# Two buffers for head squares, three high parts moved into the first stick-breaking head, new beginnings of both attentions and a new mixer end, in a one-core fp32 transformer program

## The chip, the cores and the metric

The program runs on one core of a Trainium2 chip, which has TensorE (PE), VectorE (DVE), ScalarE (ACT), GpSimd (POOL), and SyncE (SP), whose queue issues the loads. The metric is the device time in microseconds (us), lower is better. The input x has 512 rows of 1024 numbers; everything is float32.

## The reference

Two blocks follow each other. The first has two layers, an mLSTM and short-convolution mixer and then a grouped-query attention, each with an MLP. The second has one layer with three branches, a cross-attention to a memory, and a gated FFN.

```python
def attention_mixer(hc, hx, ...):                # first attention: 16 query heads, 4 key heads of 64
    qx = apply_axial_rope(rms_norm(heads(px[..., :nq], ATT_HEADS), q_g), cos, sin)
    kx = apply_axial_rope(rms_norm(...), cos, sin)
    k_all = concat([kc, kx]); v_all = concat([vc, vx])     # 256 context + 512 latent rows
    return gqa_attend(qx, k_all, v_all) @ w_out

def stick_breaking_attention(q, k, v):           # 8 heads of 64, queries in 4 blocks of 128
    log_1mb = where(mask, log_sigmoid(-z), 0.0)            # z = q k^T / 8
    later = cumsum(log_1mb, reverse=True) - log_1mb
    return where(mask, exp(log_sigmoid(z) + later), 0.0) @ v

def s5_ssm(u, ...):                               # ends in a gated linear unit
    ya, yb = split(y @ glu_w, 2)
    return ya * sigmoid(yb)

mixed = concat([rms_norm(o_sb), rms_norm(o_conv), rms_norm(o_ssm)])
x = x + mixed @ w_out
q = rms_norm((hx @ wq).reshape(..., 4, 256), q_g)         # cross-attention, 4 heads of 256
x = x + softmax(q k^T / 16) v @ wo                         # 256 rows of memory
```

## The kernel before

Activations lie transposed, channels on the partitions. The weights are 307 tiles of 128 x 1024 numbers, used once each and in one order. SP loads a tile into `RAW` (two slots); ACT's `high(t)` (L1327) writes its rounded high part into `HL` (ring of 4 tiles), POOL's `lows` (L552, two halves of a tile) subtracts to get the low part, and PE forms a product as three products of high and low parts (L675, L693, L716). High parts of the activations are in `HA`, low ones in `HB`, in PSUM (`PS`) what PE adds up. ACT runs `AHEAD` = 3 tiles ahead of PE.

Each engine's program is written out by hand in the order in which it runs, and semaphores join them: `wait_ge(S("hn_low"), 12)` holds the engine and everything behind it. The places of the change are these, in the order of the program.

**First attention.** Twelve head jobs (`HJOBS`) of the input projection's result, four of keys and eight of queries, are normalized (`head_scale`), rotated (`head_rope`, L2407 to L2410), rounded by ACT (`hn_high`) and split by DVE (`head_low`, L2417). SP copies keys (20 small DMAs, `KHL`, `HB`, `H`; L506) and then queries per head (`QB`, `QC`) into the form in which 64 channels fill 128 partitions. ACT's `fixed` (L1601 on) fills constant rows. Then 16 heads run: PE's scores (L1007) into PSUM, DVE's four maxima a head (`att_max`, L2438) and a shift (L2445), ACT's exponentials into `PROBS` (three buffers), POOL's low parts of them (L585, six a head), PE's values (L1043), and DVE's `att_out`: a reciprocal (L2454) and a product into `RC`. Each two heads ACT's `att_high` and DVE's `att_low` (L2459) split `RC` into `HA`.

**Key and query heads of the second block** (`HEADS2`, six jobs): ACT makes a reciprocal root into `HR` and its square into `HT` (L1693); DVE's `heads_scale` refines it (L1923, L1926) and scales (L1931). The same function serves the cross-attention's queries (`HEADS3`, four jobs). Between these jobs DVE does the taps of a convolution (L2555).

**Stick-breaking attention.** ACT copies four `BT` arrays, then per head: exponentials of the scores into `AB` (L1769), `Exp` (L1772), `Ln` (L1774), and, once PE has added up the sums (L1184), the last exponentials (L1777). DVE does scans of the SSM beside it (L2539 to L2542).

**Mixer end.** The three branches are squared, summed on PE by `mix_sum` (L1212), put to the root by `mix_root` (ACT L1793, DVE L2693, L2694), scaled (L2700) and split (L2706) for the output projection, whose products are L693 in `MIX_ORDER`. The SSM branch is made by `gate(c)`: `GT` = exp(-gate), plus 1, reciprocal (L2712), times the value.

**Cross-attention.** `xa_scores` (L1266), sixteen of 128 queries, wait for all four scaled heads; `xa_bias`, `xa_probs` on DVE, turning (L1275) and `xa_values` (L1284) follow.

## Time and profile before

| | |
|---|---|
| time before, median of 3 runs | 2576.72 us (2576.31 to 2576.83) |
| the profiled execution | 2574.0 us, its span 2572.2 us |
| busy in it | PE 2440.2 us (95%), DVE 1489.2 (58%), POOL 1061.4 (41%), ACT 909.2 (35%) |
| mean granted TensorE clock | 0.975 of full speed |

Times in the rows are microseconds from the start of the profiled span, of one execution. An engine's share is its busy time over the span; PE's 95% is an average over stages.

### The profile page before, as it was taken

The page shows a single profiled execution, that of the slowest core. Times are in us where ns is not written, and L with a number is a line of the kernel's source. Part 1 is how long each engine was busy: PE and PEld are TensorE (multiplying, and loading weights), DVE is VectorE, ACT ScalarE, POOL GpSimd, SP SyncE. Part 2 cuts the span into 40 slices and gives each one's busy share as a digit, 9 for nine tenths or more (in the row PEclk, how much of TensorE's full clock was granted, in tenths as well). Part 3 has the DMA queues.
Part 4 walks back from the last instruction along what each step waited for, and adds up shares of the span by engine and source line. Part 5 has one row for each costly group of instructions (what it writes and reads, how often), then busy time and mean ns, then how long its engine had stood idle before and what let it go on. Part 6 is the DMA issues. An engine that isn't in the chain of part 4 may idle for free.

```text
span 2572.2 us, 31875 instructions
## 1 busy us (share of the span) xinstructions
PE 2440.2 (95%) x11898; PEld 2076.5 (81%) x11898; DVE 1489.2 (58%) x2031; ACT 909.2 (35%) x1427; POOL 1061.4 (41%) x809
## 2 busy tenths in 40 slices
PE   7999889999999999699999999998899889999999
PEld 7899789999999997466788888777554666788887
DVE  8756866746465645988642123469798343543433
ACT  3222333312131324677542233344444343322222
POOL 1534132534353422278644467355400332444444
PEclk7999999999999999899999999999899999999999
DMA  6433112323333331411222322233300221232323
GB/s 240 136 110 131 34 59 81 132 99 124 106 115 115 107 107 42 112 37 44 78 83 91 105 91 90 82 107 99 106 1 1 66 66 41 82 99 93 102 92 107
DMA packets 68854, 232.22 MB, mean 90 GB/s; under 512 B 8048, under 2 KB 10992, under 8 KB 68592
## 3 DMA queue, kind: packets, MB, share of 16 engines
q1 hardware_dynamic: 68720, 230.35, 27.4%
q8 instruction: 94, 1.54, 0.2%
q14 instruction: 40, 0.33, 0.0%
HBM read 219.57 MB, written 2.10 MB: 86 GB/s over the span
## 4 chain that ended last, share of the span: by engine, by line
PE 74%; DVE 11%; issue 7%; POOL 5%; ACT 2%; DMA 1%; SPq 0%; POOLq 0%; DVEq 0%; ACTq 0%
PE PS L675 53%; PE PS L693 8%; POOL HL L552 4%; PE PS L716 2%; DVE RD L2454 2%; PE PS L1184 1%; DVE ADJ L2080 1%; PE PS L1171 1%; PE PS L1007 1%; PE PS L1284 1%; DVE SM L2438 1%; DVE OG L2279 1%; PE PS L1197 1%; PE PS L1145 1%; PE PS L1135 1%
## 5 line engine op out<-in xcount | busy, mean ns | idle before, releaser
L552 POOL TENSOR_TENSOR HL<-RAW,HL 128x512 fp32r<-128x512 f32 x614 | 895.9, 1481 | 1365.1 <-ACT HL L1327 1364.7
L675 PE MATMUL PS<-HID,HL 128*128 128x384 f32 (+1 forms) x2832 | 562.1, 359 | 1.3 <-DVE HID L2024 1.3
L675 PE MATMUL PS<-HA,HL 128*128 128x512 f32 (+2 forms) x2592 | 553.5, 365 | 9.6 <-DVE VA L2388 2.3
L675 PEld LDWEIGHTS PS<-HID,HL 128*128 128x128 f32 x2832 | 509.5, 188 | 52.2 <-DVE HID L2024 1.7
L675 PE MATMUL PS<-HB,HL 128*128 128x512 f32 (+2 forms) x2592 | 539.0, 359 | 0.0
L675 PEld LDWEIGHTS PS<-HA,HL 128*128 128x128 f32 x2592 | 465.4, 190 | 75.8 <-issue 21.5
L675 PEld LDWEIGHTS PS<-HB,HL 128*128 128x128 f32 x2592 | 463.1, 188 | 50.7
L1327 ACT ACTIVATE HL<-RAW 128x1024 fp32r<-128x1024 f32 x307 | 323.3, 1054 | 485.0 <-PE PS L675 383.8
L2080 DVE CUSTOM_DVE_ANT_0 ADJ<-ADA,CB 128x1024 f32<-128x1024 f32 x160 | 264.0, 1650 | 15.6 <-DMA ADA<-adastream 6.0
L2000 DVE SCALAR_TENSOR_TENSOR X<-PS,MOD,X 128x256 f32<-128x256 f32 (+1 forms) x160 | 80.6, 545 | 289.2 <-PE PS L675 275.4
L2029 DVE TENSOR_TENSOR T<-T 128x768 f32<-128x768 f32 (+1 forms) x64 | 70.1, 1095 | 200.8 <-ACT T L1388 200.5
L585 POOL TENSOR_TENSOR PL<-PA,PH 128x512 fp32r<-128x512 f32 x96 | 124.4, 1305 | 56.2 <-ACT PH L1641 54.6
L693 PE MATMUL PS<-HA,HL 128*128 128x384 f32 (+1 forms) x576 | 128.3, 379 | 17.4 <-DVE HA L1970 6.8
L693 PEld LDWEIGHTS PS<-HA,HL 128*128 128x128 f32 x576 | 108.3, 197 | 35.5 <-issue 11.0
L1388 ACT ACTIVATE T<-PS 128x384 f32<-128x384 f32 (+1 forms) x96 | 46.8, 523 | 238.9 <-PE PS L675 162.6
L693 PE MATMUL PS<-HB,HL 128*128 128x384 f32 (+1 forms) x576 | 122.7, 370 | 8.0 <-DVE HB L2706 5.8
L693 PEld LDWEIGHTS PS<-HB,HL 128*128 128x128 f32 x576 | 106.5, 192 | 21.2 <-DVE HB L2706 6.6
L1344 ACT ACTIVATE T<-X 128x512 f32<-128x512 f32 (+2 forms) x64 | 43.5, 684 | 209.0 <-issue 73.4
L1998 DVE TENSOR_TENSOR X<-PS,X 128x512 f32<-128x512 f32 x40 | 27.6, 691 | 147.1 <-PE PS L675 135.2
L2024 DVE TENSOR_TENSOR HID<-T,HID 128x768 fp32r<-128x768 f32 (+1 forms) x64 | 75.4, 1179 | 2.3
L2798 DVE RECIPROCAL T<-T 128x512 f32<-128x512 f32 x22 | 73.8, 3353 | 0.8
L1639 ACT ACTIVATE PA<-PS 128x512 f32<-128x512 f32 x96 | 57.2, 596 | 38.9 <-PE PS L1043 28.3
(379 smaller groups left out, 2627.5 us busy)
## 6 DMA issues: line engine op xcount, KB each, us to landing
RAW<-wstream SPq DMA_DIRECT2D x307, 512.0 KB, 3.7
ADA<-adastream SPq DMA_DIRECT2D x80, 512.0 KB, 4.2
EARLY<-adastream SPq DMA_DIRECT2D x16, 512.0 KB, 14.7
QB<-QH SPq DMA_DIRECT2D x32, 128.0 KB, 2.3
X<-x_in SPq DMA_DIRECT2D x8, 384.0 KB, 6.8
QC<-QL SPq DMA_DIRECT2D x16, 128.0 KB, 2.3
out<-X SPq DMA_DIRECT2D x8, 256.0 KB, 2.6
X<-mem SPq DMA_DIRECT2D x1, 1024.0 KB, 5.8
```

The lines of the kernel that those rows point to most:

```text
L552: a = pool.tensor_tensor(HL[:, t % RING, 1, half], RAW[:, t % RAW_RING, half], HL[:, t % RING, 0, half].bitcast(F32), ALU.subtract)
L585: pool.tensor_tensor(rest, full, high.bitcast(F32), ALU.subtract).then_inc(S("att_prob"), 1)
L675: mm = pe.matmul(PS[:, bk, 0:hi - lo], w[:, wp, k * P:(k + 1) * P], a[:, ap, lo:hi], start=(k == 0 and (wp, ap) == (0, 0)), stop=(k == nk ...
L693: mm = pe.matmul(PS[:, bk, 0:hi - lo], HL[:, tt % RING, wp, k * P:(k + 1) * P], a[:, ap, lo:hi], start=(k == order[0] and (wp, ap) == (0, 0)),
L716: mm = pe.matmul(PS[:, bk, 0:width], H(k)[:, ap, b * P:(b + 1) * P], HL[:, t % RING, wp, kk * width:(kk + 1) * width], start=(k == 0 and ( ...
L1327: act.activation(HL[:, t % RING, 0, :], RAW[:, t % RAW_RING, :], ACT.Copy).then_inc(S("w_hi"), 1)
L1639: act.activation(full, halves(PS[:, 4 + g % 2, :]), ACT.Exp, scale=HEAD_DIM ** -0.5).then_inc(S("att_exp"), 1)
L2000: a = dve.scalar_tensor_tensor(X[:, m, p:q], src, MOD[:, gate[0], gate[1] * KC + m, c:c + 1], X[:, m, p:q], ALU.mult, ALU.add)
L2024: dve.tensor_tensor(HID[:, j, 1, lo:hi], T2[:, j % 2, lo:hi], HID[:, j, 0, lo:hi].bitcast(F32), ALU.subtract).then_inc(S("hid_ready"), 1)
L2029: dve.tensor_tensor(T2[:, j % 2, lo:hi], T1[:, j % 2, lo:hi], T1[:, j % 2, lo:hi], ALU.mult).then_inc(S("hid_v"), 1)
L2080: dve.tensor_tensor_reduce(ADJ[:, :], tile, CB[:, v, :], 1.0, 0.0, ALU.mult, ALU.add, dst).then_inc(S("ada_done"), 1)
L2798: dve.reciprocal(T1[:, j % 2, x], T1[:, j % 2, x]).then_inc(S("ffn_step"), 1)
```

## The change

- **Beginning of the first attention.** The key copies are issued among the last weight loads, for two key jobs each as soon as these are split. `fixed_keys` spreads the constant rows over ACT's slots. DVE splits only jobs 0 to 5 and in an earlier slot; POOL splits job 6 before the attention and 7 to 11 in heads 1, 3, 5, 7, 9. The last job's rotation is done in four parts in heads 1, 3, 5, 7. PE waits for the scaled jobs and first does `keep_clock(20)`: 40 matmuls whose result nobody uses. Two of the three `PROBS` buffers now lie in X's context region, so the load of the memory waits for the attention's end. ACT's `att_high` and DVE's `att_low` move to even heads, ACT's behind the fifth of the six exponentials, DVE's behind the first two maxima.
- **Head squares.** `HT` is used by job number modulo 2, and ACT no longer waits for the scaling of the job before.
- **Three high parts** move from ahead of the `BT` copies into the first stick-breaking head, between its `Ln` and its last exponentials.
- **Mixer end.** PE makes both gates before both values. ACT makes a reciprocal of 1 + exp(-gate) as exp(-ln(...)), DVE refines it with one step: three scalar_tensor_tensor a gate instead of a tensor_scalar, a reciprocal and a product. `mix_root(1)` goes ahead of `gate(0)`. `mix_sum(6)` and `(7)` go one block of products earlier on PE.
- **Beginning of the cross-attention.** PE's scores of a head wait for that head alone. The last head's root moves behind ACT's second exponential, and its scaling is done by DVE in five parts after scores 2 to 6.

The diff, cut to its core:

```diff
-        PROBS = [(PH01[:, i], PL01[:, i], PA01[:, i]) for i in range(2)]
+        PROBS = [(XR[:, 2 * i:2 * i + 2, 0:256], XR[:, 4 + 2 * i:6 + 2 * i, 0:256], X[:, 4 + 2 * i:6 + 2 * i, 0:256])
...
+        LATE_ROPE = [1, 3, 5, 7]
+        LATE_HIGH = 8
+        LATE_LOW = [1, 3, 5, 7, 9]
...
-            stretch(t, T_OUT1 + RING)
+            stretch(t, T_OUT1 + 1)
 
             def move(dst, src, name):
                 sp.dma_start(dst.bitcast(F32), src.bitcast(F32)).then_inc(S(name), 16)
 
-            sp.wait_ge(S("hn_low"), 4)
             for kv in range(KV_HEADS):
+                if kv % 2 == 0:
+                    sp.wait_ge(S("hn_low"), kv + 2)
                 p, c = slice(64 * (kv % 2), 64 * (kv % 2) + 64), kv // 2
                 move(KHL[0:64, kv, :], KH[p, c, :], "k_in")
                 move(KHL[64:P, kv, :], KL[p, c, :], "k_in")
                 for i in range(3):
                     s = 3 * kv + i
                     move(H(s // 2)[0:64, s % 2, 0:256], KH[p, c, 256 * i:256 * i + 256], "k_in")
-            weights(T_OUT1 + RING)
+                if kv == 1:
+                    stretch(T_OUT1 + 1, T_OUT1 + 3)
+            stretch(T_OUT1 + 3, T_OUT1 + RING + 1)
...
+            sp.wait_ge(S("att_values"), 6 * ATT_HEADS)
             load(X[:, :, 0:NCTX], mem, "mem_in")
...
+            def head_low(j):
+                hi, lo = HSPLIT[j]
+                pool.wait_ge(S("hn_low"), j)
+                pool.wait_ge(S("hn_high"), j + 1)
+                pool.tensor_tensor(lo, HJOBS[j][2], hi.bitcast(F32), ALU.subtract).then_inc(S("hn_low"), 1)
+
+            head_low(6)
             for g in range(6 * ATT_HEADS):
 
+                if g % 6 == 0 and g // 6 in LATE_LOW:
+                    head_low(7 + LATE_LOW.index(g // 6))
...
-            pe.wait_ge(S("hn_low"), len(HJOBS))
+            keep_clock(20)
+            pe.wait_ge(S("hn_scaled"), len(HJOBS))
...
             for c in range(2):
                 glu(GATE_BANK[c], 2 + c)
+            for c in range(2):
                 glu(VALUE_BANK[c], c)
 
             def mix_ready(m):
-                if m == 6:
+                if m == MIX_ORDER[5]:
...
-            pe.wait_ge(S("hq_scaled"), 4)
-
             def xa_scores(n):
                 h, b = n // 4, n % 4
+                if b == 0:
+                    pe.wait_ge(S("hq_scaled"), h + 1)
...
+                if h < 2:
+                    pe.wait_ge(S("hq_scaled"), 4)
...
+                if 4 <= i < 10:
+                    fixed_keys(i - 4)
+                for j, job in enumerate(HJOBS[:-1]):
+                    if job[0] == i - 3:
+                        head_high(j)
                 if i == SLOTS:
-                    fixed()
-                for j, job in enumerate(HJOBS):
-                    if job[0] == i - 3:
-                        act.wait_ge(S("hn_ready"), j + 1)
-                        act.activation(HSPLIT[j][0], job[2], ACT.Copy).then_inc(S("hn_high"), 1)
+                    fixed_queries()
...
-                if g % 6 == 0 and n >= 3 and n % 2:
-                    att_high((n - 3) // 2)
+                if g % 6 == 3 and n == LATE_HIGH:
+                    head_high(len(HJOBS) - 1)
+                if g % 6 == 4 and n >= 2 and n % 2 == 0:
+                    att_high((n - 2) // 2)
...
-                    if j:
-                        act.wait_ge(S(hd.name + "_scaled"), j)
                     act.wait_ge(S(hd.name + "_rsqrt"), 3 * j + 2)
-                    act.activation(hd.ht[:, 0, 0:n], hd.hr[:, j % 2, 0:n], ACT.Square).then_inc(S(hd.name + "_rsqrt"), 1)
+                    act.activation(hd.ht[:, j % 2, 0:n], hd.hr[:, j % 2, 0:n], ACT.Square).then_inc(S(hd.name + "_rsqrt"), 1)
...
-            for k in range(5, 8):
-                high(t + k + AHEAD)
...
                 act.activation(ab, ab, ACT.Ln, bias=1.0).then_inc(S("sb_ln"), 1)
+                if h == 0:
+                    for k in range(AHEAD):
+                        high(t + k)
...
-                act.wait_ge(S("glu_done"), 2 * c + 1)
+                act.wait_ge(S("glu_done"), c + 1)
                 act.activation(GT[:, c, :], PS[:, GATE_BANK[c], :], ACT.Exp, scale=-1.0).then_inc(S("glu_exp"), 1)
+                act.wait_ge(S("glu_exp"), 3 * c + 1)
+                act.activation(GR[:, c, :], GT[:, c, :], ACT.Ln, bias=1.0).then_inc(S("glu_exp"), 1)
+                act.wait_ge(S("glu_exp"), 3 * c + 2)
+                act.activation(GR[:, c, :], GR[:, c, :], ACT.Exp, scale=-1.0).then_inc(S("glu_exp"), 1)
...
+            mix_root(1)
             gate(0)
-            mix_root(1)
-            gate(1)
             mix_high(2)
             mix_high(3)
+            gate(1)
...
-                for j, job in enumerate(HEADS3.jobs):
+                for j, job in enumerate(HEADS3.jobs[:-1]):
...
+                if n == 1:
+                    heads_rsqrt(HEADS3, 3)
...
+            def rope_part(j, part):
+                dst = HJOBS[j][2]
+                if part == 0:
+                    link(dve.stream_shuffle(HTL[:, :], dst, SWAP))
+                elif part == 1:
+                    link(dve.tensor_tensor(HTL[:, :], HTL[:, :], CS[:, 1, :], ALU.mult))
+                elif part == 2:
+                    link(dve.tensor_tensor(dst, dst, CS[:, 0, :], ALU.mult))
+                else:
+                    dve.tensor_tensor(dst, dst, HTL[:, :], ALU.add).then_inc(S("hn_ready"), 1)
...
-            for i in range(n_jobs + 4):
-                if i < n_jobs:
-                    head_scale(i)
-                if 1 <= i <= n_jobs:
+            for i in range(n_jobs):
+                head_scale(i)
+                if i:
                     head_rope(i - 1)
                     dve.sem_inc(S("hn_ready"), 1)
-                if i >= 4:
-                    head_low(i - 4)
+                if 3 <= i < 9:
+                    head_low(i - 3)
...
-                if n >= 3 and n % 2:
-                    att_low((n - 3) // 2)
                 if n:
                     att_out(n - 1)
                 if n + 2 < ATT_HEADS:
                     att_max(n + 2, 0)
                     att_max(n + 2, 1)
+                if n >= 2 and n % 2 == 0:
+                    att_low((n - 2) // 2)
+                if n in LATE_ROPE:
+                    dve.wait_ge(S("att_out"), n)
+                    rope_part(len(HJOBS) - 1, LATE_ROPE.index(n))
...
-                parts_of = [(hd.hr[:, j % 2, 0:n], PS[:, 5 + 2 * (j % 2), 0:n], hd.ht[:, 0, 0:n])]
+                parts_of = [(hd.hr[:, j % 2, 0:n], PS[:, 5 + 2 * (j % 2), 0:n], hd.ht[:, j % 2, 0:n])]
...
-                dve.wait_ge(S("glu_exp"), c + 1)
-                link(dve.tensor_scalar(GT[:, c, :], GT[:, c, :], 1.0, None, ALU.add))
-                link(dve.reciprocal(GT[:, c, :], GT[:, c, :]))
-                dve.wait_ge(S("glu_done"), 2 * c + 2)
-                dve.tensor_tensor(UU[:, c, :], PS[:, VALUE_BANK[c], :], GT[:, c, :], ALU.mult).then_inc(S("glu_out"), 1)
+                dve.wait_ge(S("glu_exp"), 3 * c + 3)
+                link(dve.scalar_tensor_tensor(GT[:, c, :], GT[:, c, :], 1.0, GR[:, c, :], ALU.add, ALU.mult))
+                link(dve.scalar_tensor_tensor(GR[:, c, :], GT[:, c, :], 2.0, GR[:, c, :], ALU.subtract, ALU.mult))
+                dve.wait_ge(S("glu_done"), 3 + c)
+                dve.scalar_tensor_tensor(UU[:, c, :], PS[:, VALUE_BANK[c], :], -1.0, GR[:, c, :], ALU.mult,
+                                         ALU.mult).then_inc(S("glu_out"), 1)
...
-            for j in range(4):
+            for j in range(3):
                 heads_scale(HEADS3, j)
             t += 8
+
+            def last_head(part):
+                r, total, sq = HR3[:, 1, :], PS[:, 7, :], HT3[:, 0, :]
+                if part == 0:
+                    dve.wait_ge(S("hq_rsqrt"), 8)
+                    link(dve.tensor_tensor(sq, r, r, ALU.mult))
+                elif part == 1:
+                    link(dve.scalar_tensor_tensor(sq, total, 256 * EPS, sq, ALU.add, ALU.mult))
+                elif part == 2:
+                    link(dve.scalar_tensor_tensor(r, sq, 3.0 * 256, r, ALU.subtract, ALU.mult))
+                elif part == 3:
+                    link(refined(XQ[:, 6, :], XQ[:, 6, :], r, 256))
+                else:
+                    refined(XQ[:, 7, :], XQ[:, 7, :], r, 256).then_inc(S("hq_scaled"), 1)
...
+                if 2 <= n < 7:
+                    last_head(n - 2)
```

On DVE, at the end of the first attention's preparation and in its first heads, the kernel before has these rows (L2407 to L2410 rotate a job, L2417 is a low part, L2438 a maximum; `SM` is small, `QL` the queries' low part):

```order
L2417 TENSOR_TENSOR QL<-QA,QH 128x512
L2407 STREAM_SHUFFLE HT<-QA 128x512
L2408 TENSOR_TENSOR HT<-HT,CS 128x512
L2409 TENSOR_TENSOR QA<-QA,CS 128x512
L2410 TENSOR_TENSOR QA<-QA,HT 128x512
L2417 TENSOR_TENSOR QL<-QA,QH 128x512 x4
L2438 TENSOR_REDUCE SM<-PS 128x1 x4
L2445 TENSOR_SCALAR QC<-PS 1x512
```

The changed kernel has these rows at the same place, from the last but one rotation on (L1966 is the scaling, L2483 a maximum, L2490 a shift, L2451 the first part of the last rotation):

```order
L1966 SCALAR_TENSOR_TENSOR QA<-QA,X 128x512
L2442 STREAM_SHUFFLE HT<-QA 128x512
L2443 TENSOR_TENSOR HT<-HT,CS 128x512
L2444 TENSOR_TENSOR QA<-QA,CS 128x512
L2445 TENSOR_TENSOR QA<-QA,HT 128x512
L2483 TENSOR_REDUCE SM<-PS 128x1 x4
L2490 TENSOR_SCALAR QC<-PS 1x512
...
L2483 TENSOR_REDUCE SM<-PS 128x1 x2
L2451 STREAM_SHUFFLE HTL<-QA 128x512
L2483 TENSOR_REDUCE SM<-PS 128x1 x2
```

The last rotation and five low parts have left the rows ahead of the first maxima; the parts of the rotation stand between the maxima of later heads.

On ACT, between the convolution's end and the first stick-breaking head's last exponentials, the kernel before has:

```order
L1747 ACTIVATE CH<-CY 128x512 x2
L1327 ACTIVATE HL<-RAW 128x1024 x3
L1755 ACTIVATE BT<-PS 128x512 x4
...
L1772 ACTIVATE AB<-AB 128x1280
L1774 ACTIVATE AB<-AB 128x1280
L1777 ACTIVATE AB<-PS 128x128
```

The changed kernel has there:

```order
L1775 ACTIVATE CH<-CY 128x512 x2
L1781 ACTIVATE BT<-PS 128x512 x4
...
L1798 ACTIVATE AB<-AB 128x1280
L1800 ACTIVATE AB<-AB 128x1280
L1348 ACTIVATE HL<-RAW 128x1024 x3
L1806 ACTIVATE AB<-PS 128x128
```

The three high parts (`HL<-RAW`) have moved past the copies and past the head's logits to stand right ahead of its last exponentials.

On PE, at the mixer's end, the kernel before has (`YS,SMALL` are the gates and values, `SQM,CST` the branch sums):

```order
L1223 MATMUL PS<-YS,SMALL 128x512 x8
L693 MATMUL PS<-HB,HL 128x512 x12
L693 MATMUL PS<-HA,HL 128x512 x24
L1212 MATMUL PS<-SQM,CST 128x512 x2
L693 MATMUL PS<-HB,HL 128x512 x12
```

The changed kernel has:

```order
L1241 MATMUL PS<-YS,SMALL 128x512 x8
L710 MATMUL PS<-HB,HL 128x512 x12
L710 MATMUL PS<-HA,HL 128x512 x18
L1230 MATMUL PS<-SQM,CST 128x512 x2
L710 MATMUL PS<-HA,HL 128x512 x6
L710 MATMUL PS<-HB,HL 128x512 x12
```

The two branch sums stand six product rows earlier, so six product rows now follow them before the `HB` products.

## Rows read from the trace of the kernel before

**Rows 1.** The page's chain that ended last, shares of the span by engine.

```profile
PE 74%; DVE 11%; issue 7%; POOL 5%; ACT 2%; DMA 1%; SPq 0%; POOLq 0%; DVEq 0%; ACTq 0%
```

**Rows 2.** Stretches: us, PE, PEld, DVE, ACT, POOL busy, clock, DMA share, GB/s.

```profile
1068.00:1088.00 20.00, 0.82 (x2) 0.50 (x2) 18.43 (x31) 9.61 (x16) 0.16 (x1) 0.56 0.64 159
1088.00:1100.00 12.00, 9.85 (x34) 6.63 (x33) 8.83 (x10) 3.57 (x6) 2.70 (x3) 0.60 0.00 0
```

**Rows 3.** Timeline before the first attention, DVE: start, us, instruction, [idle before].

```profile
1081.37 0.69 DVE L2417 TENSOR_TENSOR QL<-QA,QH 128x512 fp32r<-128x512 f32 x1
...
1084.90 2.50 DVE L2417 TENSOR_TENSOR QL<-QA,QH 128x512 fp32r<-128x512 f32 x4
1088.57 1.82 DVE L2438 TENSOR_REDUCE SM<-PS 128x1 fp32r<-128x768 f32 x2 [1.18 <-PE PS L1007]
```

**Rows 4.** Timeline of the same stretch, ACT and PE.

```profile
1076.49 0.31 ACT L1601 ACTIVATE IDR<-CST 128x128 fp32r<-128x128 f32 x1 [3.83 <-DMA HB<-KH]
1087.45 1.65 PE L1007 MATMUL PS<-KHL,QB 128*128 128x512 f32 x4 [19.18 <-DVE QL L2417]
```

**Rows 5.** Waits in 1060 to 1110: us in total, times, longest.

```profile
DVE SM L2438 <- PE PS L1007: 6.1, 8, 2.0
```

**Rows 6.** Timeline of DVE in the attention's loop, and of POOL near its end.

```profile
1157.06 3.36 DVE L2454 RECIPROCAL RD<-PS 64x512 f32<-64x512 f32 x1
...
1164.34 0.96 DVE L2438 TENSOR_REDUCE SM<-PS 128x1 fp32r<-128x768 f32 x1 [0.49 <-PE PS L1007]
...
1166.50 0.72 DVE L2459 TENSOR_TENSOR HA<-RC,HA 128x512 fp32r<-128x512 f32 x1
1167.26 3.36 DVE L2454 RECIPROCAL RD<-PS 64x512 f32<-64x512 f32 x1
...
1176.57 3.36 DVE L2454 RECIPROCAL RD<-PS 64x512 f32<-64x512 f32 x1
...
1237.02 11.73 POOL L585 TENSOR_TENSOR PL<-PA,PH 128x512 fp32r<-128x512 f32 x9 [0.20 <-ACT PH L1641]
```

**Rows 7.** The page's DMA issues: queue, count, KB each, us from issue to landing.

```profile
RAW<-wstream SPq DMA_DIRECT2D x307, 512.0 KB, 3.7
X<-mem SPq DMA_DIRECT2D x1, 1024.0 KB, 5.8
```

**Rows 8.** Timeline of ACT and PE at the key and query heads.

```profile
1797.42 0.42 ACT L1693 ACTIVATE HT<-HR 128x256 f32<-128x256 f32 x1 [4.83 <-DVE KM L1931]
1799.47 2.07 PE L1078 MATMUL PS<-SQ,CST 128*128 128x256 f32 x4 [4.68 <-ACT SQ L1676]
```

**Rows 9.** Timeline of DVE and ACT about the three high parts and first stick-breaking head.

```profile
1831.62 1.76 DVE L2542 TENSOR_TENSOR X<-X,BX 128x512 f32<-128x512 f32 x1
...
1838.09 1.06 ACT L1327 ACTIVATE HL<-RAW 128x1024 fp32r<-128x1024 f32 x1 [3.54 <-DMA RAW<-wstream]
...
1856.04 1.27 ACT L1774 ACTIVATE AB<-AB 128x1280 f32<-128x1280 f32 x1
1859.01 0.28 ACT L1777 ACTIVATE AB<-PS 128x128 f32<-128x128 f32 x1 [1.70 <-PE PS L1184]
```

**Rows 10.** The page's group of POOL's low parts: busy, mean ns, idle before.

```profile
L552 POOL TENSOR_TENSOR HL<-RAW,HL 128x512 fp32r<-128x512 f32 x614 | 895.9, 1481 | 1365.1 <-ACT HL L1327 1364.7
```

**Rows 11.** Timeline at the mixer's end; PE's products there, ns min/median/max.

```profile
1981.97 3.35 DVE L2712 RECIPROCAL GT<-GT 128x512 f32<-128x512 f32 x1
...
2002.42 0.69 ACT L1793 ACTIVATE RSG<-PS,EPSC 128x512 f32<-128x512 f32 x1 [5.32 <-PE PS L1212]
2008.19 1.22 PE L693 MATMUL PS<-HB,HL 128*128 128x512 f32 x2 [5.80 <-DVE HB L2706]
...
L693 PE MATMUL PS<-HA,HL x24: 387/400/722, 1989.6 to 2000.3; 128*128 128x512 f32 x24
```

**Rows 12.** Timeline of PE at the cross-attention's beginning.

```profile
2111.76 1.65 PE L1266 MATMUL PS<-KM,XQ 128*128 128x256 f32 x3 [4.94 <-DVE XQ L1931]
2121.78 1.55 PE L1284 MATMUL PS<-XT,VM 128*128 128x512 f32 x3
```

37 lines of the change are left out of this document (21 added, 16 removed).

## The prediction

> **What bounds the kernel now.** I read first the page's chain of work that ended last [rows 1]: PE holds 74% of it, DVE 11%, POOL 5%. So a change pays only where PE stands still for another engine. I therefore went through the timeline of each stage that the diff touches and looked at which instruction PE (or, in the attention, DVE) waits for last. Five such places appear: the first attention's start, where PE stood 19.18 us [rows 4]; its loop, in which DVE is nearly always busy and sets the period [rows 6]; the key and query heads, with a PE wait of 4.68 us [rows 8]; the mixer end, 5.80 us [rows 11]; the cross-attention's beginning, 4.94 us [rows 12].
>
> **The first attention's start.** DVE is the end of this wait: it rotates and splits, and its first maximum starts at 1088.57 [rows 3]. Moved away from ahead of it are a low part, the last rotation and four low parts: from the start of the one at 1081.37 to the end of the four at 1084.90 + 2.50 = 1087.40, 6.03 us. A further low part, of job 6, goes too (0.69, as the one at 1081.37). DVE then waited 1.18 for PE, whose scores start when the last low part is done [rows 3, 4]; in the changed kernel PE waits for the scaled jobs, which are done about 3 us before the rotation ends, so its 1.65 us of scores lie beside the rotation. Sum 6.03 + 0.69 + 1.18 = **7.9**. For this nothing else may end later than about 1080.7. ACT's constant rows ended a wait for the key copies at 1076.49 [rows 4]; what follows there is shorter than before, since six fills have been moved into earlier slots, and the copies themselves are issued earlier, so 1078 is my estimate. The 40 idle matmuls start where PE's wait starts, 1087.45 - 19.18 = 1068.27, and at some 0.2 us each (four scores take 1.65, 0.41 each, at the low clock [rows 2, 4], half of that at the full one) end near 1076.5. Neither is the bound.
>
> These matmuls do a second thing. In 1068 to 1088 the granted clock was 0.56 and PE was busy 0.82 of 20 us; in the next 12 us it was still 0.60 with PE busy 9.85 [rows 2]. That is the half level, 1.2 GHz, behind an idle stretch. DVE's maxima waited 6.1 us in all for the scores in the ramp [rows 5], 1.18 of which is counted. Were the clock full from the start, most of the other 4.9 would be half as long or gone; but the idle matmuls end some 1.5 us before the scores and each wait has parts that the clock does not touch. I take **1.4**, with 0 and 3 as ends.
>
> **Its loop.** From reciprocal to reciprocal a head takes 1176.57 - 1167.26 = 9.31 us, and one with a low part 1167.26 - 1157.06 = 10.20 [rows 6]. So a low part costs 0.89 where it stands, between the shift and the reciprocal. Between the maxima, DVE waits 0.49 for the scores [rows 6]: a low part of 0.72 there fills that wait and costs about 0.3. Seven of them gain 7 x 0.6 = 4.1. The four parts of the rotation are new: 0.69 each, beside the same wait in odd heads, 0.2 to 0.85 each, about 2.3 in sum. Net **1.8** less. Bounds: 3.4 less if all four are hidden; 3 more if GpSimd's work stands in the way of the eleven inserted operations, below. Five low parts come to POOL in the loop, some 1.3 us each (the unit of the run of nine, 11.73 / 9) [rows 6]; POOL has six such units in a head of 9.3, 7.8 us, and with a seventh 9.1, still under the period. DVE sets it.
>
> **Its end.** ACT's last `att_high` before the end now stands behind the fifth exponential of head 14 and waits for DVE's product `RC`, so POOL's run of nine, which starts at 1237.02 without a gap between its units [rows 6] and ends the attention, starts late: **+1.5** (0 to 3). The memory's load, formerly issued early, now waits for the attention's last value and takes 5.8 us to land [rows 7]; the norm's first squares need it, and I expect the residual additions to cover all but **+0.5** (0 to 4). The attention in sum: -7.9 - 1.4 - 1.8 + 1.5 + 0.5 = **-9.1**.
>
> **Head squares.** ACT waited 4.83 us for the scaling before it, at 1797.42, and all that it issues behind that comes late, PE's sum of squares by 4.68 [rows 8]. With a second buffer ACT no longer waits there. But DVE's scaling, which every job still needs, ended just before 1797.42 and stands behind the convolution's taps, which do not move; the gain is what ACT's high parts and their loads come earlier. I take **-2.5**, between 0 (DVE is what ends it) and -4.7 (the whole PE wait).
>
> **Three high parts.** Where they stood, the last of them waited 3.54 us for its load [rows 9], and DVE's scans beside POOL's low parts were slow: 1.76 us [rows 9] for a tensor_tensor of 128 x 512 that elsewhere takes 0.69 [rows 3]. Gone from there, the copies come earlier and the scans run free: **-1.9**. At the new place, `Ln` ends at 1856.04 + 1.27 = 1857.3 and the last exponentials start at 1859.01 [rows 9]. Two high parts of 1.06 fit with a stall of 0.4. The third needs a free slot of `RAW`, that is POOL's low of the first (two halves of 1.48, [rows 10]) and then a load of 3.7 [rows 7]: 1857.3 + 1.06 + 2.96 + 3.7 + 1.06 = 1866.1, and the exponentials start 7 us later than before. PE goes on with the next head's scores meanwhile, and heads overlap by about half: **+2.9** (0 to 7). Head squares and high parts together: -2.5 - 1.9 + 2.9 = **-1.5**, with -4.5 and +3 as ends.
>
> **Mixer end.** PE's last products of the mixer wait to 2008.19 for the last branch's split. Backwards: split and scaling and root on DVE, ACT's root at 2002.42, which waited 5.32 for PE's sums, and these for the gates [rows 11]. A gate has a reciprocal of 3.35; the new form has two operations of 0.69 and one in place of the product, and ACT's two activations of some 0.69 in front. On DVE that is 2 x (3.35 - 1.4) = 3.9, and 2 x 0.4 for the separate addition of 1 (an estimate, two thirds of such an operation). And the sums stand one block of products earlier, six products at the median of 0.400, 2.4 us [rows 11]. 3.9 + 0.8 + 2.4 = **7.1** less; ACT's two more activations a gate lie beside DVE's splits. It can't exceed about 8.2, PE's wait of 5.80 and the 2.4 of products that come to lie behind the sums. Least: 3, if the gates only shift the wait.
>
> **Cross-attention's beginning.** The scores waited 4.94 us for the last head's scaling and start at 2111.76 [rows 12]; heads 0 to 2 are ready before. They start 5.0 earlier. But the first values wait for the last head too: it takes five operations on DVE of 0.69 to 1.3 us between the scores' maxima, and ACT's root behind the second exponential. Before, values started at 2121.78, 10.0 behind the scores; I see 12 now, so 2 of 5 is given back: **-3.0** (-5 to 0).
>
> **The sum.** -9.1 - 1.5 - 7.1 - 3.0 = -20.7. The profiled execution took 2574.0 (its span 2572.2 and 1.8 around it), so it would be 2553.3; it is 2.7 below the median of the runs shown, to which I give the same -20.7: 2576.7 - 20.7 = **2556.0**.
>
> **The rivals.** (a) The forecast: its own range 2549 to 2563, chance 0.66. (b) DVE and POOL get in each other's way in the attention's loop. For it: operations of one form took 0.69 and 1.76 us, the second beside POOL [rows 3, 9], and POOL is busy most of each head [rows 6]. Eleven inserted operations each longer by 1.07 to 1.3 are 12 to 14 us: 2568. Against it: the low part in the loop took 0.72 where it stood [rows 6], with POOL busy then too. 0.12. (c) The second square buffer gives nothing, since DVE ends the wait, and the stick-breaking head pays 5 rather than 2.9: 2.5 + 2.1 more, 2560. 0.12. (d) The attention starts no earlier, because the key copies or constants end last: the wait of 3.83 on ACT for copies [rows 4] speaks for it, that they are issued earlier against; 7.9 + 1.4 are lost, 2565. 0.08. (e) Slower: ACT's `att_high` now stands among the exponentials and waits for `RC`, which DVE makes after its reciprocal of 3.36 [rows 6]; the exponentials behind it, PE's values and so the next reciprocal come late in each of seven even heads. It decides from 20.7 / 7 = 3.0 us a head; at 4 us the time is 2576.7 - 20.7 + 28 = 2584. Against it: four exponentials' work is buffered ahead in three buffers. 0.02.
>
> A rule of the Trainium skill (SBUF — State Buffer, section "Who interferes with whom") speaks for (b): a VectorE instruction with two inputs in SBUF contends with a GpSimd instruction that reads SBUF, and the one first issued keeps the shared ports until it ends. By that rule the split and three of the rotation's parts would be blocked wherever POOL is running, the shuffle not. By that rule the sum would be that of (b). The two times of one form agree with it, 0.69 and 1.76; the low part's 0.72 in the loop does not.
>
> **How the numbers follow.** Low end 2548: (a)'s bounds all on the good side would give about 2543, which I count as rare. High end 2565: it takes in (c) and (d), and leaves (b) and (e), 0.14, and the tails of (a) outside. A change of 0.2%, 5.2 us, is about what a measurement of this kernel can tell from none. All of (a) to (d) lie more than that below the time before: faster 0.96, same 0.02, slower 0.02.
>
> **What would show it.** DVE's first maximum at some 1080.5, PE's wait ahead of it near 10 rather than 19, the clock of 1088 to 1100 above 0.8; seven splits of about 0.7 between maxima, head periods of 9.3 to 9.9; PE's wait before the last mixer products gone or under 1; scores of the cross-attention 5 us nearer to their projection's end, and a wait before the first values; in the first stick-breaking head an ACT wait for `RAW` of some 5 us. The prediction is wrong if rotation parts or splits last over 1.5 us, if the maximum still starts near 1088, or if PE stands over 5 us in the stick-breaking part.

## The result and the profile after

The changed kernel took 2565.61 us in the median of 16 runs (2561.93 to 2574.5), the kernel before 2576.77 (16 runs, 2573.57 to 2579.53): ratio 0.9962, interval 0.9954 to 0.9970, that is 9.8 us (7.7 to 11.9) less; the two medians lie 11.2 apart. Differences in us below are worked out from the ratios. The forecast was 20.7 less. The time lies 0.6 us above its range. The profiled execution took 2564.4 us, its span 2562.6.

The page's chain of the changed kernel has less "issue" (2% for 7%) and less POOL (2% for 5%) than [rows 1], and more PE:

```profile
PE 81%; DVE 11%; ACT 3%; issue 2%; POOL 2%; DMA 1%; SPq 0%; DVEq 0%; ACTq 0%; POOLq 0%
```

**The first attention's start.** DVE's timeline, changed kernel, answers to [rows 3]:

```profile
1073.00 1.75 DVE L2444 TENSOR_TENSOR QA<-QA,CS 128x512 f32<-128x512 f32 x1
...
1084.78 0.69 DVE L2445 TENSOR_TENSOR QA<-QA,HT 128x512 f32<-128x512 f32 x1
1085.69 1.82 DVE L2483 TENSOR_REDUCE SM<-PS 128x1 fp32r<-128x768 f32 x2 [0.22 <-DVE QA L2445]
```

The first maximum follows the rotation at once. Ahead of it one operation took 1.75: it took 0.68 in the kernel before, and now stands beside job 6's low part, which the change gave to POOL. The rows are from the kernel before, then of POOL from the changed kernel:

```profile
1068.63 0.68 DVE L2409 TENSOR_TENSOR QA<-QA,CS 128x512 f32<-128x512 f32 x1
```
```profile
1072.49 1.71 POOL L593 TENSOR_TENSOR QL<-QA,QH 128x512 fp32r<-128x512 f32 x1
```

PE and the stretches in the same place answer to [rows 4] and [rows 2]:

```profile
1072.47 8.80 PE L767 MATMUL PS<-CST 128*128 128x256 f32 x40
1083.14 0.94 PE L1025 MATMUL PS<-KHL,QB 128*128 128x512 f32 x4 [1.88 <-ACT QC L1626]
1086.70 1.87 PE L1025 MATMUL PS<-KHL,QB 128*128 128x512 f32 x4 [2.62 <-DVE SM L2483]
```
```profile
1069.00:1083.00 14.00, 10.16 (x43) 7.90 (x42) 13.37 (x20) 8.00 (x13) 4.91 (x3) 1.00 0.49 130
1083.00:1100.00 17.00, 12.56 (x47) 8.96 (x48) 12.12 (x15) 6.46 (x11) 4.80 (x4) 0.70 0.00 0
```

The clock is at the full level during the 40 idle matmuls and down to 0.70 on average right behind, after two idle times of PE of 1.88 and 2.62 us. In the loop, where [rows 6] show 9.31 and 10.20 for a head, an even head now takes 1124.89 - 1115.30 = 9.59:

```profile
1115.30 3.36 DVE L2499 RECIPROCAL RD<-PS 64x512 f32<-64x512 f32 x1
...
1124.89 3.36 DVE L2499 RECIPROCAL RD<-PS 64x512 f32<-64x512 f32 x1
...
1130.62 0.67 DVE L2453 TENSOR_TENSOR HTL<-HTL,CS 128x512 f32<-128x512 f32 x1
...
1149.68 1.70 DVE L2455 TENSOR_TENSOR QA<-QA,CS 128x512 f32<-128x512 f32 x1
```
```profile
1130.44 2.02 POOL L602 TENSOR_TENSOR PL<-PA,PH 128x512 fp32r<-128x512 f32 x1
...
1149.50 1.34 POOL L602 TENSOR_TENSOR PL<-PA,PH 128x512 fp32r<-128x512 f32 x1
```

The eleven inserted operations took 0.67 to 0.74, but for the one at 1149.68: it began 0.18 us after an operation of POOL and ended about 0.5 after it, 1.70 long. In each of the eleven other traces with this beginning of the attention the same one took 0.67. The one at 1130.62 also began 0.18 after an operation of POOL, and there POOL's was the one held: 2.02 rather than 1.3.

**Head squares.** In [rows 8] PE waited 4.68 for ACT's square, and ACT for DVE's scaling. Now PE waits for that scaling itself. The run of 14 taps (L2555 before, L2603 now) is longer: first the row of before, then of the changed kernel. DVE's groups of operations over the whole stage of taps (1697.4 to 1795.6 before, 1693.4 to 1794.9 now) follow in the same order: busy time, mean ns of one, idle before.

```profile
1776.88 18.67 DVE L2555 SCALAR_TENSOR_TENSOR CY<-CH,PCT,CY 128x512 f32<-128x512 f32 x14
```
```profile
1774.14 20.73 DVE L2603 SCALAR_TENSOR_TENSOR CY<-CH,PCT,CY 128x512 f32<-128x512 f32 x14
...
1798.16 2.05 PE L1096 MATMUL PS<-SQ,CST 128*128 128x256 f32 x4 [6.74 <-DVE KM L1966]
```
```profile
L2555 DVE SCALAR_TENSOR_TENSOR CY<-CH,PCT,CY 128x512 f32<-128x512 f32 x60 | 67.4, 1189 | 0.0
L1926 DVE SCALAR_TENSOR_TENSOR HR<-HT,HR 128x512 f32<-128x512 f32 x8 | 6.3, 785 | 0.3
L1923 DVE SCALAR_TENSOR_TENSOR HT<-PS,HT 128x512 f32<-128x512 f32 x8 | 5.4, 681 | 9.2 <-ACT HT L1693 9.2
L1931 DVE SCALAR_TENSOR_TENSOR KS<-KS,HR 128x512 f32<-128x512 f32 x4 | 3.7, 935 | 0.1
```
```profile
L2603 DVE SCALAR_TENSOR_TENSOR CY<-CH,PCT,CY 128x512 f32<-128x512 f32 x60 | 64.2, 1136 | 0.0
L1961 DVE SCALAR_TENSOR_TENSOR HR<-HT,HR 128x512 f32<-128x512 f32 x8 | 7.5, 939 | 0.3
L1966 DVE SCALAR_TENSOR_TENSOR KS<-KS,HR 128x512 f32<-128x512 f32 x4 | 6.6, 1658 | 0.1
L1958 DVE SCALAR_TENSOR_TENSOR HT<-PS,HT 128x512 f32<-128x512 f32 x8 | 5.4, 681 | 11.5 <-ACT HT L1720 11.5
```

All taps together took 3.2 us less, not more. The keys' scalings took 2.9 more, the refinements of the roots (`HR`) 1.2 more, and DVE waited 2.3 longer for ACT's squares. Together this is near the 3.3 us by which the stage grew.

**Three high parts.** ACT's timeline in the first stick-breaking head answers to [rows 9]:

```profile
1850.32 1.27 ACT L1800 ACTIVATE AB<-AB 128x1280 f32<-128x1280 f32 x1
1851.50 1.99 ACT L1348 ACTIVATE HL<-RAW 128x1024 fp32r<-128x1024 f32 x2
1858.38 1.06 ACT L1348 ACTIVATE HL<-RAW 128x1024 fp32r<-128x1024 f32 x1 [4.90 <-DMA RAW<-wstream]
1859.35 1.40 ACT L1806 ACTIVATE AB<-PS 128x128 f32<-128x128 f32 x4
```
The third high part waits 4.90 us for its load, and the four exponentials, whose sums are long ready, run in one piece behind it. PE stands 2.18 us for them and then runs the next head's products slower; the last row is the same four products in the kernel "both back" (below):

```profile
1859.66 0.49 PE L1189 MATMUL PS<-QS,KS 64*128 64x128 f32 x2 [2.18 <-ACT AB L1806]
...
1865.38 3.62 PE L1153 MATMUL PS<-UU,BT 128*128 128x512 f32 x4
```
```profile
1862.21 1.88 PE L1153 MATMUL PS<-UU,BT 128*128 128x512 f32 x4
```

The stretch that holds the end of this head and most of the next was granted 0.84 of the clock, here first; in the trace of before, second, the like stretch had all of it:

```profile
1853.00:1875.00 22.00, 19.82 (x64) 10.72 (x64) 21.32 (x35) 8.18 (x15) 7.07 (x6) 0.84 0.35 120
```
```profile
1859.00:1881.00 22.00, 21.60 (x80) 12.17 (x80) 21.11 (x45) 8.46 (x16) 0.00 (x0) 1.00 0.00 1
```

**Mixer end and cross-attention.** PE's timeline answers to [rows 11] and [rows 12], the last row is the stretch behind the values' beginning. Ahead of it stand two waits of the kernel before, ahead of its branch sums, that the changed kernel has no more:

```profile
1989.60 1.67 PE L693 MATMUL PS<-HA,HL 128*128 128x512 f32 x6 [0.86 <-DVE HA L2706]
...
1994.65 6.02 PE L693 MATMUL PS<-HA,HL 128*128 128x512 f32 x18 [3.38 <-DVE HA L2706]
```
```profile
1991.88 1.88 PE L1230 MATMUL PS<-SQM,CST 128*128 128x512 f32 x4
1993.19 1.96 PE L710 MATMUL PS<-HA,HL 128*128 128x512 f32 x6
1999.56 4.46 PE L710 MATMUL PS<-HB,HL 128*128 128x512 f32 x12 [4.41 <-DVE HB L2754]
...
2110.68 1.70 PE L1305 MATMUL PS<-XT,VM 128*128 128x512 f32 x3 [1.96 <-DVE XQ L1966]
```
```profile
2111.00:2125.00 14.00, 12.88 (x39) 6.84 (x38) 5.11 (x18) 4.44 (x14) 0.00 (x0) 0.88 0.01 1
```

**Stages.** Since the executions differ by some us in places that the change does not touch, I compare lengths within a trace, between events that every kernel has. Columns: *start*, from ACT's 1st to 3rd high part; *attention*, from the 107th high part (the first attention's weights are in by then) to the last head's reciprocal; *taps*, first to last tap of the convolution; *heads*, first to last stick-breaking logits on PE; *to gates*, from the 178th high part (in the MLP before the second block) to the gates' first product, which holds taps and heads; *mixer*, from there to the 219th high part; *cross*, from the 227th high part to the last value. The last column is the median and the ratio to the kernel before on the same chip.

| kernel | start | attention | taps | heads | to gates | mixer | cross | median, ratio |
|---|---|---|---|---|---|---|---|---|
| before | 15.9 | 218.3 | 98.1 | 107.2 | 359.8 | 29.1 | 93.6 | 2576.8 |
| changed | 20.4 | 210.4 | 101.4 | 112.1 | 363.3 | 21.3 | 92.1 | 2565.6, 0.9962 |
| changed again | 19.5 | 209.4 | 101.5 | 113.8 | 365.4 | 21.3 | 93.7 | 2571.2, 0.9970 |
| one square buffer | 17.5 | 209.1 | 98.1 | 113.7 | 363.9 | 21.3 | 93.6 | 2569.4, 0.9965 |
| high parts back | 19.3 | 209.2 | 101.4 | 107.2 | 363.4 | 21.3 | 93.6 | 2558.8, 0.9923 |
| high parts back, again | 18.9 | 209.0 | 101.4 | 107.2 | 361.9 | 21.3 | 90.5 | 2559.0, 0.9927 |
| both back | 20.3 | 209.4 | 98.1 | 107.2 | 359.5 | 21.3 | 90.7 | 2560.1, 0.9931 |
| mixer end alone | 18.6 | 218.3 | 98.1 | 107.2 | 359.9 | 21.3 | 94.1 | 2569.2, 0.9963 |
| attention alone | 19.8 | 209.1 | 98.1 | 107.2 | 356.8 | 28.9 | 92.5 | 2568.3, 0.9962 |
| cross-attention alone | 20.1 | 218.2 | 98.1 | 107.2 | 359.7 | 29.3 | 90.5 | 2574.1, 0.9986 |
| both back, no idle matmuls | 20.8 | 209.2 | 98.1 | 107.2 | 358.2 | 21.3 | 90.8 | 2558.6, 0.9928 |
| high parts after the copies | 16.0 | 209.2 | 98.1 | 107.2 | 357.8 | 21.3 | 90.8 | 2554.7, 0.9910 |
| the same, two square buffers | 19.3 | 209.4 | 101.5 | 107.2 | 358.6 | 21.3 | 93.5 | 2563.6, 0.9939 |
| the same, earlier last head | 20.7 | 209.3 | 98.2 | 107.2 | 356.3 | 21.3 | 89.8 | 2556.7, 0.9909 |
| third high part behind the head | 17.5 | 209.2 | 98.2 | 111.7 | 360.4 | 21.3 | 90.5 | 2560.2, 0.9936 |

Taps, heads and mixer repeat to 0.4 us (heads with three high parts in them to 1.7); "to gates" scatters by 3 us, the start by 5. The trace of before had the shortest start of all, which may be why it lay 2.7 below its median. In the start, the same 64 products of the modulation took 10.55 us on PE there, at a granted clock of 0.67, and 13.65 in the changed kernel's trace, at 0.50.

```profile
35.22 10.55 PE L645 MATMUL PS<-CV,EARLY 128*128 128x2 f32 x64
```
```profile
37.11 13.65 PE L662 MATMUL PS<-CV,EARLY 128*128 128x2 f32 x64
```

The cross-attention's scatter goes with the granted clock. From the first value's product to the last's, the kernel with the high parts back took 35.67 us in one trace and 32.60 in the other, with the same waits of PE (1.96 and 0.47):

```profile
2110.58:2146.25 35.67, 30.77 (x91) 16.47 (x92) 12.94 (x44) 11.60 (x35) 0.00 (x0) 0.86 0.00 0
```
```profile
2105.50:2138.10 32.60, 27.68 (x91) 15.49 (x92) 12.94 (x44) 11.56 (x35) 0.00 (x0) 0.96 0.00 1
```

### The profile page after: what moved, and what is told of

Read it like the earlier page. It is cut to its first block, busy times and chain, and to the rows that moved or that the text cites. A ratio compares the mean times of both kernels' runs of the same rounds, so it can differ in the third digit from the quotient of the medians.

```text
span 2562.6 us, 31972 instructions
## 1 busy us (share of the span) xinstructions
PE 2454.3 (96%) x11938; PEld 2087.5 (81%) x11938; DVE 1481.6 (58%) x2025; ACT 911.0 (36%) x1431; POOL 1069.9 (42%) x815
## 4 chain that ended last, share of the span: by engine, by line
PE 81%; DVE 11%; ACT 3%; issue 2%; POOL 2%; DMA 1%; SPq 0%; DVEq 0%; ACTq 0%; POOLq 0%
PE PS L692 56%; PE PS L710 8%; PE PS L733 4%; DVE CY L2603 2%; PE PS L1202 1%; DVE RD L2499 1%; PE PS L662 1%; PE PS L1189 1%; PE PS L1305 1%; PE PS L1215 1%; DVE OG L2314 1%; POOL XR L602 1%; PE PS L1025 1%; DVE SM L2483 1%; PE PS L1153 1%
## 5 line engine op out<-in xcount | busy, mean ns | idle before, releaser
L710 PEld LDWEIGHTS PS<-HA,HL 128*128 128x128 f32 x576 | 107.2, 195 | 28.7 <-issue 10.0
L710 PEld LDWEIGHTS PS<-HB,HL 128*128 128x128 f32 x576 | 106.1, 192 | 19.5 <-DVE HB L2754 4.8
L1365 ACT ACTIVATE T<-X 128x512 f32<-128x512 f32 (+2 forms) x64 | 43.5, 684 | 209.2 <-issue 73.4
L602 POOL TENSOR_TENSOR XR<-X,XR 128x512 fp32r<-128x512 f32 x64 | 82.1, 1300 | 27.1 <-ACT XR L1668 26.9
L2861 DVE TENSOR_SCALAR T<-T 128x512 f32<-128x512 f32 x22 | 10.4, 474 | 103.3 <-ACT T L1924 103.3
```

What stands on the lines that cost most here:

```text
L602: pool.tensor_tensor(rest, full, high.bitcast(F32), ALU.subtract).then_inc(S("att_prob"), 1)
L710: mm = pe.matmul(PS[:, bk, 0:hi - lo], HL[:, tt % RING, wp, k * P:(k + 1) * P], a[:, ap, lo:hi], start=(k == order[0] and (wp, ap) == (0, 0)),
```

## The experiments

The diffs here are cut to their core, `...` marks a cut. Theories 1 and 2 are those of the text ahead of each result.

**One square buffer in the changed kernel.**

```diff
+                    if j:
+                        act.wait_ge(S(hd.name + "_scaled"), j)
...
-                    act.activation(hd.ht[:, j % 2, 0:n], hd.hr[:, j % 2, 0:n], ACT.Square)
+                    act.activation(hd.ht[:, 0, 0:n], hd.hr[:, j % 2, 0:n], ACT.Square)
```

> The changed kernel with the head squares back in one buffer, everything else as changed. Theory 1 (the second buffer gives nothing: the taps and scalings of VectorE end each wait, and ScalarE's earlier high parts put GpSimd's low parts onto more taps): this kernel is 1 to 2 us faster than the changed one, its last tap comes 3 to 5 us nearer to the first tap (98 rather than 101.4 us), and ScalarE's wait of about 4.8 us before the square is back without harm. Theory 2 (the buffer gains 2.5 us as forecast and the missing time is elsewhere): this kernel is 2 to 3 us slower than the changed one.

Ratio 0.9965 (0.9952 to 0.9978), the same as the changed kernel's. The taps went back from 101.4 to 98.1 us, as theory 1 said, but not by its mechanism: with one buffer more of the taps are slow, not fewer (27 of 62 took over 1.2 us, in the changed kernel 24). In the whole the interval of 3.3 us either way can't tell the theories apart. The stick-breaking heads stayed at 113.7.

**High parts back in the changed kernel.**

```diff
+            for k in range(5, 8):
+                high(t + k + AHEAD)
             t += 8
...
-                if h == 0:
-                    for k in range(AHEAD):
-                        high(t + k)
```

> The changed kernel with the three high parts back ahead of the BT copies. Theory 1 (the third high part's wait for its load holds the exponentials of the first stick-breaking head; the stall of some 5 us is larger than the 3 us that the move gains before it): 1 to 2 us faster than the changed kernel; the copies start some 3 us later against the last tap, and the exponentials follow the sums within 1 us. Theory 2 (the stall is covered by the next head's work, the move is a gain of 2 us or more): 2 us slower than the changed kernel.

Ratio 0.9923 (0.9910 to 0.9936): 10 us faster than the changed kernel, far more than either theory. The heads took 107.2, as before. The profiled execution was the slowest of its five (2566.8), so its stages don't show the gain.

**Both back.**

> The changed kernel without the second buffer and without the moved high parts: the three other parts alone. Theory 1 (the two parts cost together 3 to 4 us): 3 to 4 us faster than the changed kernel, near 2562 on a chip where the kernel before takes 2576.8. Theory 2 (they give together 1.5 us as forecast): 1.5 us slower than the changed kernel.

Ratio 0.9931 (0.9918 to 0.9944), 17.8 us below the kernel before. This is what the attention, the mixer end and the cross-attention are worth together; my three terms for them were 9.1 + 7.1 + 3.0 = 19.2. Alone, in the next three runs, they give 9.5 + 9.8 + 3.6 = 22.9, each with 2 to 3 us of uncertainty, so that the two sums can't be told apart. Against "one square buffer", which differs from it in the high parts' place alone, the trace has 363.9 - 359.5 = 4.4 more to the gates, and 93.6 - 90.7 = 2.9 more in the cross-attention; the times differ by 0.0034, 8.8 us.

**Mixer end alone, on the kernel before.**

> The kernel before with the new mixer end alone. Theory 1 (the stage gains what the trace of the changed kernel shows between the gates and the last products): 7.8 us less in the stage and 7 to 8 us less in the whole. Theory 2 (time gained there is given back later, which would explain part of the missing gain): 7.8 in the stage, but under 5 in the whole.

Ratio 0.9963 (0.9951 to 0.9976), 9.5 us; the stage 29.1 to 21.3. Theory 1: no sign of anything given back.

**Attention alone, on the kernel before.**

> The kernel before with the new beginning of the first attention alone (late splits and rotation parts in the loop included). Theory 1: the parts add up, so this one is worth what the traces of the changed kernel and of the three so far show between the last weights of the projection and the next projection, 7 to 8 us: first maximum 7.2 earlier, ramp unchanged, heads of 9.5 and 9.6 in place of 9.3 and 10.2, the last two heads 1.1 longer. Theory 2 (the forecast): 9.1 us, the ramp 1.4 shorter too.

Ratio 0.9962 (0.9950 to 0.9975), 9.8 us; the trace has 9.2 less to the last reciprocal and 7.1 less to the 178th high part. First maximum to first reciprocal is 19.9 us, against 20.1 before. The whole can't tell 7.5 from 9.1; the ramp is theory 1's.

**Cross-attention alone, on the kernel before.**

> The kernel before with the new beginning of the cross-attention alone. Theory 1: scores 5.0 us and values 3.0 us earlier as forecast, but the granted clock falls to about 0.9 behind the new wait before the first values, and 1.4 us of the 3.0 are given back; in the whole 1 to 2 us, which five rounds hardly tell from none. Theory 2 (the forecast): 3.0 us in the whole.

Ratio 0.9986 (0.9977 to 0.9995), 3.6 us (1.3 to 5.9); the stage 93.6 to 90.5. The forecast of 3.0 (theory 2) fits, and theory 1's 1 to 2 us are not excluded. Its clock did fall behind the wait, to 0.89 in the 14 us from the first value on. From the first value to the last it is 32.6 us, 32.7 in the trace of before, where the clock was 0.91 in the last 19.5 us, and 31.2 in "attention alone", with the old beginning and the full clock. So against an undisturbed stage some 1.4 of the 3 us are given back.

**Both back, without the idle matmuls.**

```diff
-            keep_clock(20)
             pe.wait_ge(S("hn_scaled"), len(HJOBS))
```

> The three parts that gain (attention, mixer end, cross-attention; one square buffer, high parts ahead of the copies) without the 40 idle matmuls. Theory 1 (they keep the clock full only until PE stands still again, and the ramp is no shorter for them): first maximum to first reciprocal stays at 20.1 us or grows by under 0.5, the whole within 1 us of the kernel with both parts taken back. Theory 2 (they are what keeps the ramp from being longer, since scores would otherwise run at the half clock for the whole ramp): 1 to 2 us more from maximum to reciprocal.

Ratio 0.9928 (0.9913 to 0.9944) against 0.9931 with them: no difference that these runs can tell, and first maximum to first reciprocal is 20.0 us with 20.1 before (theory 1). In the stretches, the clock of the first is 0.70 without them rather than 1.00, but that of the second, where the work is, 0.64 rather than 0.70.

```profile
1069.00:1083.00 14.00, 2.34 (x6) 0.67 (x4) 13.37 (x20) 8.14 (x14) 4.89 (x3) 0.70 0.59 160
1083.00:1100.00 17.00, 12.49 (x44) 8.84 (x45) 12.25 (x17) 6.52 (x11) 4.19 (x4) 0.64 0.00 0
```

**High parts after the copies, one square buffer.**

```diff
             for g in range(4):
                 act.wait_ge(S("bt_done"), g + 1)
...
+            for k in range(AHEAD):
+                high(t + k)
             for h in range(SB_HEADS):
```

> The three parts that gain, one square buffer, and the three high parts between the BT copies and the first stick-breaking head, where ScalarE waited 12 us for the first logits in the changed kernel. Theory 1 (the high parts' place alone decides: the gain of 3 us ahead of the copies comes without the stall of 5): 3 us faster than the kernel with both parts taken back, stage from the last tap to the last logits 3 us shorter. Theory 2 (GpSimd's low parts hold up VectorE there instead, in the product behind the 6.6 us reciprocal and in the first head's work): under 1 us.

Ratio 0.9910 (0.9892 to 0.9927), 23 us below the kernel before and about 5 below "both back", whose interval it overlaps, so that a gain over it is not shown. In the trace it is 2.7 us less from the last tap to the last logits, near theory 1's 3. ACT's timeline has the same wait for the load, 4.99 us, but it ends in time for the logits, for which ACT then still waits 5.05:

```profile
1827.01 1.99 ACT L1348 ACTIVATE HL<-RAW 128x1024 fp32r<-128x1024 f32 x2
1833.99 1.06 ACT L1348 ACTIVATE HL<-RAW 128x1024 fp32r<-128x1024 f32 x1 [4.99 <-DMA RAW<-wstream]
1840.10 0.28 ACT L1798 ACTIVATE AB<-PS 128x128 f32<-128x128 f32 x1 [5.05 <-PE PS L1190]
```

**The changed kernel again, beside the next three.**

> The changed kernel itself, beside the others on the same chip. Theory 1 (stages are the same in each execution, but the start and the cross-attention's clock differ): from the attention's norm to the gates' products as in its first trace, 363.3 us after the first high part of the second block's stretch against 359.8 of before; the whole 12 us below the kernel before, within 2. Theory 2 (the key and query heads have two courses of their own and the first trace shows the bad one): another length of that stage, by over 2 us.

Ratio 0.9970 (0.9956 to 0.9984). The taps are as in its first trace, the heads 1.7 and the stage to the gates 2.1 longer (theory 2 asked for over 2), and the whole is 7.7 us below the kernel before, not theory 1's 10 to 14. So neither theory held cleanly: this stage too varies between executions.

**High parts back, again.**

> The kernel with the three high parts taken back, again: its trace showed the stage as long as the changed kernel's, while its times were 10 us lower. Theory 1 (the times were a draw of few runs): the stage 363.4 again and the whole within 2 us of the changed kernel's. Theory 2 (this kernel does in most runs better than in its profile): again 7 to 10 us faster than the changed kernel, with a shorter stage if the profile hits such a run.

Ratio 0.9927 (0.9911 to 0.9943), so theory 2 for the times: 11 us faster than the changed kernel beside it. This profile has one of the faster executions: 361.9 to the gates and 90.5 in the cross-attention.

**High parts after the copies with two square buffers.**

> The changed kernel with the high parts between the copies and the first stick-breaking head: two square buffers, no stall. Theory 1 (the second buffer costs 3.5 to 4 us by itself, in the taps): the stage is 3.5 us longer than that of the same kernel with one buffer, 361.3 against 357.8, and the whole 3 to 4 us slower than it. Theory 2 (the buffer's loss is given back once the copies are not behind the high parts): equal stages.

Ratio 0.9939 (0.9926 to 0.9952), slower by 7.5 us than the same with one buffer on another chip (the intervals just meet), and 3 slower than the high parts in their old place beside it, 0.9927. To the gates it is 0.9 us longer, not 3.5: of the 3.3 us lost in the taps most is made up before the gates. The rest of the difference is in the cross-attention, 93.5 against 90.8, and the start. So the time goes beyond theory 1 and the stage agrees more with theory 2.

**The last query head one score earlier.**

```diff
-                if n == 1:
+                if n == 0:
                     heads_rsqrt(HEADS3, 3)
...
-                if 2 <= n < 7:
-                    last_head(n - 2)
+                if 1 <= n < 6:
+                    last_head(n - 1)
```

> The three parts that gain, one square buffer, high parts after the copies, and the last query head's root and its five parts one score earlier. Theory 1 (PE's wait of 1.96 us before the first values is for the last scaling, and the clock falls behind it): the wait shrinks below 1, values some 1 us earlier, cross-attention 0.5 to 2 us shorter. Theory 2 (VectorE, busy 9.6 of the 12.5 us there, then delays the maxima and scores by as much): no difference.

Ratio 0.9909 (0.9896 to 0.9922), within 0.3 us of the one without. PE's wait before the first values is 0.25, they start 0.9 earlier, and the stage is 89.8: theory 1, at the low end, and too small to see in the times.

```profile
2104.44 3.67 PE L1305 MATMUL PS<-XT,VM 128*128 128x512 f32 x8 [0.25 <-DVE XQ L1966]
```

**The third high part behind the head's exponentials, one square buffer.**

```diff
                 if h == 0:
-                    for k in range(AHEAD):
+                    for k in range(2):
                         high(t + k)
...
                                    ACT.Exp).then_inc(S("sb_weights"), 1)
+                if h == 0:
+                    high(t + 2)
```

> The changed kernel with one square buffer and with only two of the three high parts between Ln and the last exponentials of the first stick-breaking head; the third follows those exponentials. Theory 1 (the third high part's wait for its load is the whole loss of this part, and no load is waited for any more): the stretch from the first logits to the gates is 107.8 to 109 us, as with the high parts elsewhere, not 112.3; the whole 4 us faster than the same kernel with all three together. Theory 2 (VectorE, whose scans meet GpSimd's low parts in this head, is what loses the time): 111 us or more, as with three.

Ratio 0.9936 (0.9922 to 0.9949), 7.5 us below "one square buffer" and 1.3 above "both back". So in the whole the third high part, with its wait for the load, is most of the loss, as theory 1 says. In the trace 3.1 of this lie in the cross-attention (90.5 for 93.6) and 2.0 in the heads. The heads took 111.7 all the same, as theory 2 says: here DVE's scans beside GpSimd's low parts hold PE in the second head.

```profile
1853.81 1.61 DVE L2681 TENSOR_TENSOR IN<-IN,DTM 128x512 f32<-128x512 f32 x1
...
1857.21 2.72 DVE L2693 TENSOR_TENSOR_SCAN ZZ<-PRM,IN 128x128 f32<-128x128 f32 x2
...
1860.34 0.86 DVE L2693 TENSOR_TENSOR_SCAN ZZ<-PRM,IN 128x128 f32<-128x128 f32 x2
```
```profile
1866.58 3.81 PE L1202 MATMUL PS<-SPB,CST 128*128 128x128 f32 x10 [3.19 <-DVE SPB L2728]
```

The same two scans take 0.86 or 2.72, and 0.69 has become 1.61: 2.8 us on DVE, and PE waits 3.19, in "both back" 0.41. The first logits come 1.5 us earlier than in "one square buffer", but no line ahead of them differs, so that this is scatter between executions.

## Why the prediction was wrong

**The failed step** is the term "Head squares and high parts together: -1.5", above all the +2.9 in it for the stall in the first stick-breaking head. The term was worth +8 to +10 (0.9962 and 0.9970 for the changed kernel, 0.9931 for "both back").

*Three high parts, forecast -1.9 + 2.9.* The load ended the stall, as forecast, and its length was near the forecast 7: the exponentials began at 1859.35 where the sums would have allowed some 1853. Wrong was "heads overlap by about half": the heads' stretch grew by 4.9 to 6.6. The next head's logits came 2.2 us later behind PE's wait, and PE then ran at the lower clock level. In the changed kernel it took 3.0 us longer from that head's last logits to the products behind them for the values (6.14 us, in "both back" 3.19); the two together are near the 4.9. The clock behind PE's own wait was in no term of mine for this place. With two high parts in the head the same stretch grew by 4.5 though no load held the exponentials; there PE waited for DVE, whose scans met GpSimd's low parts. Ahead of the heads something was gained, as I had said: from the last tap to the first logits it is 5.0 us less than before in the changed kernel's trace and 2.8 less with one square buffer, for my 1.9. The balance to the gates is 4.4 us lost with one square buffer and 0 to 3.5 with two; by the times the place of the three high parts costs 9 to 11, part of it in the cross-attention (below).

*Head squares, forecast -2.5 with 0 as the end "DVE is what ends it".* That end was the case. ACT's wait of 4.83 vanished and PE's became 6.74, for the same DVE. In addition the stage of taps grew by 3.3 us in each of the five traces with two buffers. The long run of 14 taps (20.73 for 18.67) suggests that the taps are the reason, but all of them together got shorter; DVE's scalings and root refinements now lie beside POOL and its waits for ACT's squares are longer. Most is made up later where the high parts are back, since the times with two buffers (0.9923, 0.9927) and with one (0.9931) are alike; with them after the copies two buffers were 7.5 us slower (0.9939 for 0.9910, on two chips), which stays open.

**What held.** *Attention:* the first maximum came 7.2 us earlier, measured from the 107th high part (57.5 to 50.3); I had said 7.9. The 0.7 is in the one DVE operation that took 1.75 for 0.68 beside the low part given to POOL (1.07, less small gains elsewhere). From the first reciprocal to the last it is 0.6 us less in the changed kernel's first trace (one inserted operation took 1.70) and 1.7 in its second, forecast 1.8 with 1.5 given back; rival (b) asked for eleven such operations and got one or none. Behind the last reciprocal the part alone lost 2.1 again (9.2 to 7.1), for my 1.5 + 0.5, but the twelve traces with it scatter there between 0.9 less and 2.5 more than before, so that neither is shown. *The clock term, 1.4, was nothing*, with or without the idle matmuls: PE's idle times lie behind them, and the clock of the work was 0.70 where I had asked for over 0.8. *Mixer end:* 7.8 for 7.1, in part by luck. The branch sums came 7.8 us earlier, behind the gates' first product, and all behind them as well. But I had expected PE's last wait gone, and 4.41 of 5.80 are left. What went are the two waits of 0.86 and 3.38 for `HA` ahead of the sums, which my sum does not name; six products of 2.0 stand behind the sums instead of ahead, and the rest is the clock of the products there. So my upper bound of 8.2 was made from the wrong waits. *Cross-attention:* scores 5.0 and values 3.0 earlier, as worked out, and 3.1 of the stage in the trace of the part alone. In the changed kernel's two traces 1.5 or nothing is left of it: behind the wait of 1.96 the clock is 0.88, and in the 20 us behind that again below full (0.91).

**The rivals.** (d), 2565, came nearest in number, but by luck: its mechanism, an attention that starts no earlier, did not happen. (c), 2560, named both mechanisms that did, with too small a stall. The rule of the Trainium skill (SBUF — State Buffer, "Who interferes with whom") that I weighed for the attention's loop decided elsewhere: VectorE operations with two SBUF inputs took 1.6 to 1.8 us instead of 0.7 beside GpSimd in the taps, the scalings and the rotation, and a pair of scans 2.7 instead of 0.9; the trace agrees with it there. In the loop, where I feared it, one operation of eleven in one of twelve traces was held. By the same section of the Trainium skill the one first issued has the ports until it ends. Here DVE began 0.18 behind POOL both at 1149.68, where DVE was held, and at 1130.62, where POOL was, by start times that are rough on POOL. So the trace agrees that one of the two is held, and can't show that the order decides which.

**The account.** "Both back" is 17.8 us below the kernel before, where I had 19.2 for its three parts. With the high parts in the first head it loses about 9, and with the second square buffer about nothing more (0.9965 and 0.9962 to 0.9970): 17.8 - 9 leaves 9 below the kernel before, and 9.8 were measured. Of the 9, the traces of "one square buffer" and "both back" have 4.4 ahead of the gates, 2.9 in the cross-attention and 1.1 behind it. What is left open are the latter two: the cross-attention takes 90.5 us in some executions and 93.6 in others, of the same program too (both in the kernel with the high parts back), and this goes with the granted clock, 0.96 and 0.86 from the first value to the last. It was 92.1 to 93.7 in five of the six traces with the second buffer or with all three high parts in the head, and 89.8 to 90.8 in the six others that have its new beginning. The mean granted clock of the whole execution was 0.973 to 0.976 in the five of "one square buffer" and 0.977 to 0.981 in the six of "both back". Why an edit 250 us ahead should decide it, no run here tells.

## What to carry to other kernels

A transfer-bound piece of work (a copy out of a small ring) may move only to where the engine behind it has a wait at least as long as the load; the same three high parts cost 9 us in one place and cost nothing that can be told a few lines earlier, where ACT otherwise waits 12 us for the logits. Before adding a buffer, follow the wait that it removes to the engine that ends it: if the next waiter needs the same engine, the wait only changes its name. Don't discount a stall for overlap unless the trace shows what the stalled engine's consumers have in stock, and count what the matrix engine loses in clock behind its own wait. And compare sums over a stage before blaming its most striking row.

## What the runs showed of the hardware

- VectorE beside GpSimd: taps of 0.74 us took about 1.77, a pair of scans 2.72 for 0.86. A changed schedule of ScalarE and so of GpSimd moves the hits: 24 of 62 taps for 27, but key scalings of 1.66 us for 0.94.
- With forty matmuls in an idle time of TensorE its granted clock was full there (1.00 for 0.70), and nothing was bought: behind them lie idle times of 1.9 and 2.6 us, and the clock of the work that follows was 0.70, without them 0.64.
- The same part of the cross-attention, from its first value to its last, with the same waits, took 32.6 us at a granted clock of 0.96 and 35.7 at 0.86, in two executions of one program.
- The first 16 to 21 us after the first weights differ by up to 5 us between executions, in work that no edit here touches. A single trace's own time is therefore no measure of a change of 10 us; stages within it are, where they repeat.
